# A hybrid decoder layer on eight cores: order of the first group's norms and of the last rows in the FFN

### What is the reference?

```python
def rms_norm(x, g):
    xf = x.astype(F32)
    y = xf * lax.rsqrt(jnp.mean(xf * xf, axis=-1, keepdims=True) + RMS_EPS)
    return (y * g.astype(F32)).astype(x.dtype)

def conv_ffn(up_ext, conv_w, conv_b, w_down):
    L = up_ext.shape[1] - CONV_STATE
    c = conv_b.astype(F32) + up_ext[:, 0:L].astype(F32) * conv_w[0].astype(F32)
    for i in range(1, CONV_WIDTH):
        c = c + up_ext[:, i:i + L].astype(F32) * conv_w[i].astype(F32)
    a = jax.nn.gelu(c[..., :D_FF], approximate=True) * c[..., D_FF:]
    return a.astype(up_ext.dtype) @ w_down

# decoder_layer: attention and pooling heads, then
    x = x + rms_norm(mix, g_post_mix)
    up = rms_norm(x, g_pre_ffn) @ w_up
    up_ext = jnp.concatenate([conv_buf.astype(up.dtype), up], axis=1)   # zeros for the prompt
    x = x + rms_norm(conv_ffn(up_ext, conv_w, conv_b, w_down), g_post_ffn)
```

### Which lines change?

In the first window, TensorE does the first 11 matmuls of each half of row groups 0 and 1 before it transposes block 5. ScalarE, VectorE and GpSimd normalise block 6 ahead of the tail of row group 0; block 7's norm stands ahead of the tail of row group 2. TensorE's wait for the mini block's transposed input is moved from the end of the seventh window to the mini up-projection of the eighth. In the last row group, the mini rows are transposed back between the two halves of columns; the mini group is squared by one instruction, its tail and its stores come ahead of those of the last row group, and the last row group is stored in two DMAs of 512 columns each. `tail_turn` gives the new order of the counts.

```diff
+def tail_turn(n):
+
+    return {MINI - 1: MINI, MINI: MINI - 1}.get(n, n)
+
...
@@ ffn_pe: down, mini_rows and the windows
-    def down(w, i, j0=0, j1=NJ):
+    def down(w, i, j0=0, j1=NJ, halves=(0, 1)):
...
-        for half in range(2):
+        for half in halves:
...
-            ins.then_inc(s.dn_mm, 1)
+            ins.then_inc(s.ym_mm, 1)
 
     for w in range(NWIN):
         if w == LAST:
+            pe.wait_ge(s.n_xT, 4 * w)
             for j in range(NJ):
                 up(w, j)
+            pe.wait_ge(s.n_xT, MINI - 3)
             mini_up()
...
             norm_tr(4)
             pe.wait_ge(s.d_wdn[0], 16)
             down(0, 0, 0, NJ // 2)
+            down(0, 1, 0, NJ // 2)
             norm_tr(5)
-            down(0, 1, 0, NJ // 2)
             pe.wait_ge(s.d_wdn[1], 16)
             down(0, 0, NJ // 2, NJ)
             down(0, 1, NJ // 2, NJ)
@@
             if w == LAST and i == 3:
                 mini_down()
-            down(w, i)
+            if w == LAST and i == 3:
+                down(w, i, halves=(0,))
+                mini_rows()
+                down(w, i, halves=(1,))
+            else:
+                down(w, i)
             if w == LAST - 1 and i == 3:
                 norm_tr(MINI)
-                pe.wait_ge(s.n_xT, MINI - 3)
-    mini_rows()
@@ ffn_act
+    def mini_sq():
+        act.wait_ge(s.d_y[MINI % 2], 16 * (MINI // 2))
+        act.wait_ge(s.ym_mm, 3)
+        act.activation(out=t.ytmp[MINI % 2][0:32, :].rearrange("p (a b) -> p a b", a=2), in_=t.ps[0:32, 0:2, :], func=AF.Square,
+                       accum_out=t.ssq2[4 + MINI % 4][0:32, 0:1]).then_inc(s.t_sq, 1)
@@
         for i in range(4):
-            if w < LAST and i < 3:
+            if w == 0 and i == 0:
+                norm_sq(5)
+                norm_sq(6)
+            elif w == 0 and i == 2:
+                norm_sq(7)
+            elif 0 < w < LAST and i < 3:
                 norm_sq(4 * w + 5 + i)
@@
-    for n in (MINI - 1, MINI):
-        for half in range(2):
-            tail_sq(n, half)
+    tail_sq(MINI - 1, 0)
+    mini_sq()
+    tail_sq(MINI - 1, 1)
@@ ffn_dve
         for i in range(4):
-            if w < LAST:
+            if w == 0 and i == 0:
+                norm_evac(4)
+                norm_mean(5)
+                norm_scale(5)
+                norm_evac(5)
+                norm_mean(6)
+                norm_scale(6)
+            elif w == 0 and i == 2:
+                norm_evac(6)
+                norm_mean(7)
+                norm_scale(7)
+            elif w == 0 and i == 3:
+                norm_evac(7)
+            elif 0 < w < LAST:
                 norm_evac(4 * w + 4 + i)
@@
+    tail(MINI)
     tail(MINI - 1)
-    tail(MINI)
@@ ffn_pool
+    def store_last():
+
+        n = MINI - 1
+        M = tail_rows(n)
+        r = WOUT * (n // 4) + 128 * (n % 4)
+        pool.wait_ge(s.n_xb, MINI - 3)
+        for half in range(2):
+            cols = slice(half * 512, (half + 1) * 512)
+            pool.wait_ge(s.t_y, 2 * tail_turn(n) + half + 1)
+            pool.dma_start(out=d.y_prompt[r:r + M, cols], in_=t.ytmp[n % 2][0:M, cols], accum_op=ALU.add).then_inc(s.d_y[n % 2], 16)
@@
         for i in range(4):
-            if w < LAST and i < 3:
+            if w == 0 and i == 0:
+                norm_power(5)
+                norm_power(6)
+            elif w == 0 and i == 2:
+                norm_power(7)
+            elif 0 < w < LAST and i < 3:
                 norm_power(4 * w + 5 + i)
@@
-    tail_power(MINI - 1)
-    store(MINI - 1)
     tail_power(MINI)
     store(MINI)
+    tail_power(MINI - 1)
+    store_last()
```

More of the change, by code:

```diff
@@ L1982, in up @@
             up_unit(pe, t, s, st, w * NJ + j, hv)
-    def down(w, i, j0=0, j1=NJ):
+    def down(w, i, j0=0, j1=NJ, halves=(0, 1)):
         n = 4 * w + i
         M = tail_rows(n)
-        for half in range(2):
+        for half in halves:
             bk = tail_banks(n)[half]
             if j0 == 0:
-                before = claim(bk, s.t_y, 2 * n + half + 1)
+                before = claim(bk, s.t_y, 2 * tail_turn(n) + half + 1)
                 pe.wait_ge(before[0], before[1])
@@ L2028, in mini_rows @@
             bk = tail_banks(MINI)[half]
-            before = claim(bk, s.t_y, 2 * MINI + half + 1)
+            before = claim(bk, s.t_y, 2 * tail_turn(MINI) + half + 1)
             pe.wait_ge(before[0], before[1])
@@ L2164, in tail_mean @@
         q = t.ssq2[4 + n % 4]
-        dve.wait_ge(s.t_sq, 2 * n + 2)
+        if n == MINI:
+            dve.wait_ge(s.t_sq, 2 * MINI)
+            mean_sq(dve, t, s, st, t.stat[4 + n % 4][0:M, 0:1], q[0:M, 0:1], D, s.t_ms)
+            return
+        dve.wait_ge(s.t_sq, 2 * MINI + 1 if n == MINI - 1 else 2 * n + 2)
         st.dve += 1
@@ L2172, in tail_scale @@
         M = tail_rows(n)
-        dve.wait_ge(s.t_rstd, n + 1)
+        dve.wait_ge(s.t_rstd, tail_turn(n) + 1)
         dve.scalar_tensor_tensor(out=t.ytmp[n % 2][0:M, half * 512:(half + 1) * 512], in0=bank(t, tail_banks(n)[half])[0:M, :],
@@ L2256, in tail_power @@
         M = tail_rows(n)
-        pool.wait_ge(s.t_ms, n + 1)
+        pool.wait_ge(s.t_ms, tail_turn(n) + 1)
         pool.tensor_tensor(out=t.stat[4 + n % 4][0:M, 2:3], in0=t.stat[4 + n % 4][0:M, 0:1], in1=t.mhalf[0:M, :],
@@ L2264, in store @@
         y = t.ytmp[n % 2]
-        pool.wait_ge(s.t_y, 2 * n + 2)
+        pool.wait_ge(s.t_y, 2 * tail_turn(n) + 2)
         if n == MINI:
@@ L2271, in store @@
             if n % 4 == 3:
-                pool.wait_ge(s.n_xb, MINI - 3 if n == MINI - 1 else n - 2)
+                pool.wait_ge(s.n_xb, n - 2)
             r = WOUT * (n // 4) + 128 * (n % 4)
             pool.dma_start(out=d.y_prompt[r:r + M, :], in_=y[0:M, :], accum_op=ALU.add).then_inc(s.d_y[n % 2], 16)
+    def store_last():
[7 more added lines that the diff above has]
+            pool.dma_start(out=d.y_prompt[r:r + M, cols], in_=t.ytmp[n % 2][0:M, cols], accum_op=ALU.add).then_inc(s.d_y[n % 2], 16)
     pool.wait_ge(s.z, 2 * NSLOT)
@@ L2356, in ffn_sp @@
     sp.wait_ge(s.d_y[0], 16 * 18)
-    sp.wait_ge(s.d_y[1], 16 * 16)
+    sp.wait_ge(s.d_y[1], 16 * 17)
 def _consts():
```

### What does the profiler show before the change?

How to read it: one execution, slowest core, us unless ns; L and a number is a source line. 1 busy time by engine, 2 the same in 40 slices (tenths; PEclk the granted TensorE clock), 3 DMA queues, 4 the chain that set the end, 5 groups by cost and what they waited for, 6 DMA issues and landing times.

```text
span 1453.6 us, 27930 instructions; the slowest of 8 cores (1446.6 to 1453.6 us)
## 1 busy us (share of the span) xinstructions
PE 1347.1 (93%) x8407; PEld 688.5 (47%) x8554; DVE 961.2 (66%) x2067; ACT 796.6 (55%) x1784; POOL 522.3 (36%) x628
## 2 busy tenths in 40 slices
PE   4789897988988989999999999999999999999997
PEld 2445564554544434444444454454454454444454
DVE  3677667777778868277467558648738837846871
ACT  3678676877776655156346335435526616634631
POOL 1543434545545353133223223313313413423321
PEclk9999899999999999999999999999999999999999
DMA  9745444576757599710310220120031040023004
GB/s 268 243 111 132 98 110 116 127 158 156 154 121 133 116 202 174 165 17 1 88 19 11 58 44 15 40 63 15 30 73 16 15 88 15 1 63 47 4 7 68
DMA packets 51089, 122.87 MB, mean 85 GB/s; under 512 B 13969, under 2 KB 23407, under 8 KB 50880
## 3 DMA queue, kind: packets, MB, share of 16 engines
q0 software_dynamic: 21040, 51.29, 22.6%
q1 hardware_dynamic: 29336, 69.66, 15.2%
q10 hardware_dynamic: 568, 0.14, 0.0%
HBM read 104.00 MB, written 37.33 MB: 97 GB/s over the span
## 4 chain that ended last, share of the span: by engine, by line
PE 75%; issue 7%; DVE 7%; ACT 5%; DMA 3%; POOL 2%; DVEq 0%; SPq 0%; ACTq 0%; POOLq 0%
PE ps L538 39%; PE ps L1997 20%; PE ps L657 4%; PE ps L757 4%; ACT P L993 2%; DVE ps L1244 2%; DMA v_prompt<-dd 1%; ACT sq_out L1029 1%; DMA W_up<-w_in 1%; PE ps L847 1%; PE ps L704 1%; PE ps L1976 1%; PE ps L696 1%; PE ps L2011 1%; DVE z L1314 1%
## 5 line engine op out<-in xcount | busy, mean ns | idle before, releaser
L2159 DVE SCALAR_TENSOR_TENSOR act_out<-ps,cwb,act_out 128x510 f32<-128x510 f32 x672 | 461.0, 743 | 157.2 <-ACT act_out L549 155.1
L549 ACT ACTIVATE act_out<-ps,cwb 128x510 f32<-128x510 f32 x352 | 273.5, 777 | 295.6 <-PE ps L538 287.8
L584 POOL TENSOR_TENSOR act_out<-act_out 128x510 bf16<-128x510 f32 x176 | 225.7, 1284 | 418.6 <-ACT act_out L556 418.6
L538 PE MATMUL ps<-xT,W_up 128*128 128x512 bf16 x1500 | 332.1, 380 | 6.6 <-DVE act_out L567 3.1
L1997 PE MATMUL ps<-W_dn,act_out 128*128 128x512 bf16 (+1 forms) x1384 | 307.4, 379 | 1.3
L538 PEld LDWEIGHTS ps<-xT,W_up 128*128 128x128 bf16 x1536 | 150.0, 98 | 184.7 <-issue 6.8
L1997 PEld LDWEIGHTS ps<-W_dn,act_out 128*128 128x128 bf16 (+1 forms) x1408 | 149.6, 107 | 146.2 <-issue 1.3
L1606 POOL TENSOR_TENSOR stat<-stat,mhalf 128x1 f32<-128x1 f32 (+1 forms) x103 | 63.3, 615 | 231.4 <-DVE stat L417 230.9
L993 ACT ACTIVATE P<-ps,nm 128x256 bf16<-128x256 f32 (+2 forms) x264 | 120.6, 477 | 41.2 <-DVE nm L1244 41.0
L538 PE MATMUL ps<-xT,W_in 128*128 128x512 bf16 x624 | 138.6, 379 | 0.8
L538 PE MATMUL ps<-xT,up_pool 128*128 128x512 bf16 x624 | 138.6, 379 | 0.8
(11 more groups left out here) (221 smaller groups left out, 1516.4 us busy)
## 6 DMA issues: line engine op xcount, KB each, us to landing
z<-xp POOLq DMA_DIRECT2D x32, 512.0 KB, 5.9
y_prompt<-z SPq DMA_DIRECT2D x32, 512.0 KB, 3.2
act_out<-xp SPq DMA_DIRECT2D x31, 512.0 KB, 4.4
x_in<-y_prompt SPq DMA_DIRECT2D x28, 512.0 KB, 3.7
y_prompt<-z POOLq DMA_DIRECT2D x24, 512.0 KB, 5.5
W_up<-w_up POOLq DMA_DIRECT2D x16, 384.0 KB, 5.6
W_dn<-w_down POOLq DMA_DIRECT2D x2, 2816.0 KB, 39.6
W_up<-w_in SPq DMA_DIRECT2D x8, 640.0 KB, 15.0
```

Source lines behind the costliest of these rows:

```text
L538: ins = pe.matmul(out=bank(t, bk), lhsT=up_weights(t, hv, j, c), rhs=t.x1nT[:, c, :], start=(c == 0), stop=(c == 7))
L549: act.activation(out=cc_of(t, k, hv)[:, 0:WOUT], in_=bank(t, up_bank(k, hv))[:, 2:512], func=AF.Identity, bias=t.cwb[:, ch, 3:4], scale=t. ...
L584: pool.tensor_tensor(out=t.a_sb[:, j, 0:WOUT], in0=cc_of(t, k, 0)[:, 0:WOUT], in1=cc_of(t, k, 1)[:, 0:WOUT], op=ALU.mult).then_inc(s.a_mul, 1)
L2159: dve.scalar_tensor_tensor(out=c, in0=bank(t, up_bank(k, hv))[:, i:i + WOUT], scalar=t.cwb[:, hv * NJ + j, i:i + 1], in1=c, op0=ALU.mult, ...
```

### How fast was the old version?

| what | value |
|---|---|
| time, median of 3 runs | 1456.5 us (1453.54 to 1665.44) |
| profiled execution, its own time | 1454.81 us |
| span of the slowest core (core 6) | 1453.6 us; the eight cores 1446.6 to 1453.6 us |
| granted TensorE clock, mean | 0.985 |
| PE busy | 1347.1 us (93%) |
| DVE busy | 961.2 us (66%) |
| ACT busy | 796.6 us (55%) |
| POOL busy | 522.3 us (36%) |
| share of the chain that ended last | PE 75%, issue 7%, DVE 7%, ACT 5%, DMA 3%, POOL 2% |

### Faster or slower?

Run time stayed within half a per cent, down by 0.48%.

The changed kernel took 1448.63 us in the median of 5 runs (1447.73 to 1450.39), against 1456.5 us in the median of 5 runs of the kernel before. The ratio is 0.9952, with a 95% interval of 0.9937 to 0.9968: 7.0 us faster (4.7 to 9.2). By the measure of 2% the two are the same.

What follows compares the result with a forecast made beforehand. The prediction took TensorE to bound the kernel in the FFN. Its terms, 4.4 + 0.9 + 1.8 = 7.1 us gained (0.5%), led to a forecast of 1449.3 us, range 1445.5 to 1454.5.

Steps and rivals of the forecast that it cites:

- the moved wait: Mini block, ahead of the eighth window: moving TensorE's wait for its transposed input frees 0.87 us more.
- the first window's term: FFN's first window: TensorE's waits of 1.82 us for block 5 and 2.54 us for block 6 go, 4.4 us gained.
- a wait taken off TensorE reaches the end in full: FFN: TensorE's matmuls follow almost without a gap, so the first window's saved wait, 4.4 us, shortens the whole kernel.
- The step by which the waits go: First window: 22 more matmuls (4.91 us) precede block 5's transposes; block 6 is ready some 4 us later, wanted near 595.
- The end's term: Kernel's end: mini tail and stores no longer follow the last row group; end near 1451.8 instead of 1453.6, 1.8 us gained.
- the 0.9 us that the transposes put into TensorE's last stretch: Kernel's end: the mini rows' transposes, 1.04 us, make the last row group complete about 0.9 us later.
- the estimate that half of a store lands in 4 us: Last row group's stores: a whole store takes 5.5 us to land, half of one an estimated 4 us.
- The case for a slower kernel: Block 7's norm late for TensorE, half stores landing no sooner than mini stores did: 1459 us; no chance of its own.

### Why was the prediction right, and where its terms missed?

The prediction was 1449.3 us (1445.5 to 1454.5), from 7.1 us gained: 4.4 in the first window, 0.9 for the moved wait, 1.8 at the end. (Taken off 1456.5, 7.1 gives 1449.4.) Measured were 1448.63 us and 7.0 us. The total was right in part by luck: the first window's term was 2.0 us too small and the end's 1.4 us too large. By the medians over the cores, from the start of the FFN's first down-projection to the end, the gain was 7.5 us: 6.4 in the first window, 0.7 for the moved wait and 0.4 at the end.

**The main cause** is that TensorE no longer stands still in the FFN's first window for the normalised blocks 5 and 6, and so its clock no longer falls behind the second of these waits. That window took 39.8 us instead of 46.2 in the median of the cores. With this part of the change alone the kernel took 1449.91 us against 1456.14, a ratio of 0.9963 (0.995 to 0.9976), and from the start of the first down-projection to the end it took 874.2 us instead of 880.5 in the median of the cores. The step "a wait taken off TensorE reaches the end in full" held: of the 6.4 us saved in the first window 6.3 were still there at the end, some 834 us later. The step by which the waits go held too. The prediction had block 6 ready some 4 us after TensorE turned to block 5's transposes and wanted only near 595 us. In the changed kernel, on core 6, those transposes began at 584.46 us, block 6 was scaled by 588.64 us, and TensorE turned to it at 594.40 us.

**The first window's term was too small.** The prediction put it at the 1.82 and 2.54 us of idle time that the rows showed, 4.4 us. Measured were 4.7 us where the clock had not fallen (44.45 to 39.78 us on core 7; it had not on core 6 either) and about 6.4 us on the six others. Two things were missed.
- The idle time that the profile shows before an instruction is counted from the shown end of the last matmul, 0.38 us after its start. In an unbroken row the next one starts after 0.22 us. Each wait so costs 0.16 us more than its bracket says, and 4.36 + 0.32 = 4.68 us agrees with the 4.67 us of core 7.
- Behind the wait of 2.54 us the granted clock fell to its lower level on six of eight cores (0.51 over 3.4 us on core 0), and the row group behind it took 1.68 us longer. The rows of the prediction were those of the slowest core, and that core was one of the two without it. Where only block 5's transposes were moved, so that this wait stayed and the 1.82 us wait went, six of eight cores still slowed down; where only block 6 was normalised earlier, so that the 2.54 us wait went and the other stayed, none did. That this wait caused the fall is thus shown; that its length rather than its place did is not, as no run had a wait of another length there. The same rows, taken from any of six other cores, would have told it before.

The page "TensorE: Matmul & The Clock Gate" of the Trainium skill, section "What's actually happening", says that the clock gate's default state is throttled, that activity releases the throttle, and that the activity window is free-running, so that the same kernel meets it at different phases from run to run. The traces fit the last point: behind the same 2.54 us wait the clock fell on 17 of 24 cores (three kernels), and not on the other 7. No run here shows the phase itself.

**The moved wait**, TensorE's wait for the mini block ahead of the eighth window, was put at 0.87 us and measured 0.73 us in the median. The stretch from the mini block's transposes to the eighth window went from 1.02 to 0.30 us; the row of the prediction came from core 6, where it was 1.24 us. That row was longer by one matmul that is missing in the trace. The same row on core 6 and on core 1 of the kernel before:

```profile
1315.06 41.38 PE L538 MATMUL ps<-xT,W_up 128*128 128x512 bf16 x188 [0.87 <-DVE x1nT_m L2148]
1310.86 41.60 PE L538 MATMUL ps<-xT,W_up 128*128 128x512 bf16 x192 [0.66 <-DVE x1nT_m L2148]
```

All 192 matmuls are there on core 1, and its wait is 0.66 us; core 6 lacks four, and its row starts 0.22 us, the pace of one matmul, too late.

**The end's term was too large**, and this is the step that failed: 1.8 us expected, 0.4 us measured, and 0.35 us in the trace when the end was changed alone. That the mini group's tail no longer follows the last row group held, and so did the 0.9 us that the transposes put into TensorE's last stretch (0.89 measured). What failed is the estimate that half of a store lands in 4 us. The first half did so in 4.1 us on core 6; the second, issued 0.9 us behind it, took 5.6 us, about what a whole store takes (5.5 us before), and the kernel ends with the second. Why the second takes longer than the first is not shown. Splitting the store gained nothing: with one DMA in its place the stretch from the mini down-projection to the end is 24.69 us instead of 25.05, since the one DMA is issued 1.96 us after the scaling began and the second half 2.21 us after it. The prediction also read the 1446.39 us of the kernel before as the start of the mini tail with its stores. That row is the store of the last prompt rows; the mini stores followed at 1449.99 and 1450.54 us. Its sum doesn't use this. The page "DMA: Bandwidth & Descriptors" of the Trainium skill, section "Anatomy of one DMA — SWDGE (gpsimd) path", gives each DMA a fixed cost of about 2.0 us beside its bytes; by that, half the bytes should not land in half the time. The 4.1 us for the first 252 KB beside 5.5 us for 504 KB agrees in kind.

**The case for a slower kernel**, block 7's norm late and the half stores no quicker than the mini stores had been, did not come. On core 6 block 7's scaling began at 600.30 us and took 1.28 us, and TensorE turned to its transposes at 604.34 us, so it was ready 2.8 us early. The second half store did land late, but the mini group's stores had been issued at 1437.00 and 1437.56 us, as TensorE's last matmul ended (1437.49), and landed by 1440.9 us, so that nothing came behind the last prompt rows.

### What carries over to other kernels?

A wait on the bounding engine costs its idle time and what comes behind it: look at the granted clock and at the time of the same work just behind the wait, and do so on several cores, as the slowest core need not be one that shows it. When a norm or another short chain feeds such an engine, put it ahead of work that nobody waits for, and give it a full stretch of matmuls to hide under. At the very end, splitting a store moves its first part forward, but only the landing of the last part counts, and here the issue of the first half delayed that of the second.

### What did the runs show of the hardware?

- In the FFN's first window, the idle stretch of TensorE of 1.8 to 1.9 us ahead of block 5's transposes never brought its clock down (0 of 24 cores in three kernels); that of 2.54 us ahead of block 6's did so on 17 of 24. Length and place differ together. Where the clock fell, it was at its lower level for 3.4 us on the core looked at, and the cost was 1.5 to 1.7 us.
- The issue of an accumulating store took GpSimd 0.86 us for 126 rows of 4 KB and 1.74 us for two of 126 rows of 2 KB.
- Two half stores issued 0.9 us apart took 4.1 and 5.6 us to land on the slowest core (3.8 to 5.2 and 5.3 to 6.2 us over all eight), and a whole one of 504 KB 5.5 us. With the store left whole in the changed kernel, one core of eight took 7.2 us for it, without a cause that the trace shows.
